# A third conditioning buffer, taken from the ring of weight blocks

**Trace summary.** The page is one execution under the profiler, slowest core; times in us unless marked ns, Lnnn a source line. Parts: engine busy times, 40 slices in busy tenths (PEclk is TensorE's granted clock), DMA queues, the critical chain, the costliest instruction groups (busy, mean ns, idle before and its releaser), DMA issues.

```text
span 2536.6 us, 36597 instructions
## 1 busy us (share of the span) xinstructions
PE 2418.4 (95%) x14933; PEld 2181.6 (86%) x14933; DVE 1893.9 (75%) x2099; ACT 1163.9 (46%) x1507; POOL 174.7 (7%) x119
## 2 busy tenths in 40 slices
PE   2599999999999999999999999999999999999997
PEld 2599987888989989989979998888898998998986
DVE  7889897878977787878777568868797555555556
ACT  0364475545533534434436446655544353443442
POOL 0002100010011011011010020001001101101001
PEclk9999999999999999999999999999999999999999
DMA  9998577887898898898865535778688656656653
GB/s 389 374 335 287 162 249 243 294 290 258 286 323 320 277 331 301 305 315 295 292 233 158 167 110 178 228 256 300 249 290 291 187 186 192 184 189 192 183 190 109
DMA packets 176396, 634.02 MB, mean 250 GB/s; under 512 B 20236, under 2 KB 20964, under 8 KB 174948
## 3 DMA queue, kind: packets, MB, share of 16 engines
q1 hardware_dynamic: 171648, 614.80, 71.7%
q0 software_dynamic: 3008, 16.32, 1.7%
q10 hardware_dynamic: 1572, 0.56, 0.1%
HBM read 629.50 MB, written 2.10 MB: 249 GB/s over the span
## 4 chain that ended last, share of the span: by engine, by line
PE 85%; DVE 7%; DMA 4%; issue 1%; ACT 1%; SPq 0%; DVEq 0%; ACTq 0%
PE PB L1554 42%; PE PB L1563 29%; PE PB L1522 8%; DMA ADR<-in_w_ada 2%; DMA RAW<-in_w_ada 2%; PE PB L1536 1%; DVE ACC L925 1%; DVE WL L1024 1%; DVE ACC L1015 1%; PE PB L1597 1%; PE PB L1456 1%; DVE CV L1197 1%; PE PB L1463 1%; PE PB L1489 1%; SPq L483 0%
## 5 line engine op out<-in xcount | busy, mean ns | idle before, releaser
L1024 DVE TENSOR_TENSOR WL<-RAW,WH 128x1024 fp32r<-128x1024 f32 (+1 forms) x800 | 994.2, 1250 | 481.4 <-ACT WH L643 480.6
L643 ACT ACTIVATE WH<-RAW 128x1024 fp32r<-128x1024 f32 (+1 forms) x800 | 832.3, 1044 | 1117.0 <-PE PB L1554 537.9
L1563 PE MATMUL PB<-HTh,WH 128*128 128x256 f32 x2176 | 620.9, 285 | 0.0
L1563 PE MATMUL PB<-HTh,WL 128*128 128x256 f32 x2176 | 616.9, 284 | 0.0
L1563 PE MATMUL PB<-HTl,WH 128*128 128x256 f32 x2176 | 616.8, 283 | 0.0
L925 DVE SCALAR_TENSOR_TENSOR ACC<-ADR,CT,ACC 128x1024 f32<-128x1024 f32 x300 | 393.0, 1310 | 59.8 <-DMA ADR<-in_w_ada 57.8
L1563 PEld LDWEIGHTS PB<-HTl,WH 128*128 128x128 f32 x2176 | 418.7, 192 | 0.8 <-issue 0.5
L1563 PEld LDWEIGHTS PB<-HTh,WH 128*128 128x128 f32 x2176 | 418.6, 192 | 0.8 <-issue 0.5
L1563 PEld LDWEIGHTS PB<-HTh,WL 128*128 128x128 f32 x2176 | 418.6, 192 | 0.0
L1554 PE MATMUL PB<-WH,T2h 128*128 128x512 f32 x1208 | 374.4, 391 | 0.0
L1554 PE MATMUL PB<-WL,T2h 128*128 128x512 f32 x1208 | 372.1, 389 | 0.0
(11 more groups left out here) (288 smaller groups left out, 2124.3 us busy)
## 6 DMA issues: line engine op xcount, KB each, us to landing
RAW<-in_w SPq DMA_DIRECT2D x512, 512.0 KB, 4.6
ADR<-in_w_ada SPq DMA_DIRECT2D x320, 512.0 KB, 5.3
RAW<-in_w_in SPq DMA_DIRECT2D x192, 512.0 KB, 4.2
RAW<-in_w_ada SPq DMA_DIRECT2D x64, 512.0 KB, 15.8
RAW<-in_w_out SPq DMA_DIRECT2D x64, 512.0 KB, 5.9
RAW<-in_w_in SPq DMA_DIRECT2D x32, 264.0 KB, 2.8
GB<-in_b_ada POOLq DMA_DIRECT2D x8, 512.0 KB, 7.6
LNG<-in_ln_g POOLq DMA_DIRECT2D x4, 1024.0 KB, 7.6
```

The source lines that it names most:

```text
L643: act.activation(WH[:, wh_slot(layer, n), 0:w], RAW[:, k, 0:w], ACT.Copy).then_inc(hi_done.sem, 1)
L1024: tt(WL[:, k, 0:w], RAW[:, k, 0:w], WH[:, wh_slot(layer, n), 0:w].bitcast(F32), ALU.subtract).then_inc(lo_done.sem, 1)
L1563: ins = mm(dst, w[:, slot[w is WL], cols], a[:, kt, :], start=first and i == 0 and j % 2 == 0, stop=last and i == 2, skip_group_check=True)
```

**Old kernel.**

- median of 3 runs: 2537.58 us (2537.12 to 2540.77)
- profiled execution: 2538.42 us, span 2536.6 us
- TensorE busy: 2418.4 us (95%)
- VectorE busy: 1893.9 us (75%)
- ScalarE busy: 1163.9 us (46%)
- HBM traffic: 249 GB/s over the span
- `ADR` block of 512 KB, issue to landing: 5.3 us median
- weight block for `w1`, `w2`, issue to landing: 4.6 us median
- SyncE's wait for an add before an `ADR` load: 470.1 us in 237 waits, and 111.2 us in 20

**Computes.**

```
cond = silu(c)
for l in range(2):
    ada = cond @ w_ada[l] + b_ada[l]
    sh_m, sc_m, g_m, sh_f, sc_f, g_f = split(ada, 6)
    h = x * (1 + sc_m) + sh_m
    y = mixer(h @ w_in[l]) @ w_out[l]      # retention, HGRN2, Mamba-2 side by side
    x = layer_norm(ALPHA * x + (1 + g_m) * y)
    h = x * (1 + sc_f) + sh_f
    y = square(relu(h @ w1[l])) @ w2[l]
    x = layer_norm(ALPHA * x + (1 + g_f) * y)
```

**Modification.**

`ADR` gets a third buffer, and the ring of weights has nine slots in place of ten, so the memory stays the same. A block now waits for the add three before it. It stands behind the load for unit n + 5. A weight load waits for the unit nine before it. The prologue keeps its 16 slots: nine in the ring and seven beside it.

```diff
-RAW_SLOTS, W_SLOTS = 10, 6
+RAW_SLOTS, W_SLOTS, ADR_SLOTS = 9, 6, 3
...
-ADA_LAG = 6
+ADA_LAG = 5
...
-        ADR = sb("ADR", [P, 2, UW])
+        ADR = sb("ADR", [P, ADR_SLOTS, UW])
...
-        ada_in = [Signal(f"ada_in{i}", 16 * 96) for i in range(2)]
+        ada_in = [Signal(f"ada_in{i}") for i in range(ADR_SLOTS)]
...
+        def adr_slot(a):
+
+            return (a - 64) % ADR_SLOTS
+
         def ada_arrived(a):
 
-            return ada_in[a % 2].sem, 16 * ((a - 64) // 2 + 1)
+            return ada_in[adr_slot(a)].sem, 16 * ((a - 64) // ADR_SLOTS + 1)
...
-                if a >= 64 + 2:
-                    sp.wait_ge(ada_mac.sem, ada_added(a - 2))
+                if a >= 64 + ADR_SLOTS:
+                    sp.wait_ge(ada_mac.sem, ada_added(a - ADR_SLOTS))
                 row, col = ADA_SEQ[q] // 12 * D + k * P, ADA_SEQ[q] % 12 * UW
-                sp.dma_start(ADR[:, a % 2, :], w_ada_r[row:row + P, col:col + UW]).then_inc(ada_in[a % 2].sem, 16)
+                sp.dma_start(ADR[:, adr_slot(a), :], w_ada_r[row:row + P, col:col + UW]
+                             ).then_inc(ada_in[adr_slot(a)].sem, 16)
...
-                w = ADR[:, a % 2, :]
+                w = ADR[:, adr_slot(a), :]
```

**Predicted.** The prediction took TensorE to set the pace where the change acts, in layer 0. Gains of 1.06 + 1.0 + 1.9 + 1.7 = 5.7 us, cut to four fifths, gave 2537.6 - 4.6 = 2533.0 us, range 2528 to 2539 us.

**After the run.** Run time stayed within half a per cent, down by 0.41%.

The changed kernel takes 2527.57 us (median of 5 runs, 2526.22 to 2529.52) against 2537.58 us (median of 5 runs, 2536.26 to 2540.77). The ratio is 0.9959, with a 95% interval of 0.9947 to 0.997: faster by 10.0 us. The profiled execution has a span of 2526.3 us; that of the kernel before had 2536.6 us.

What follows compares the result with a forecast made beforehand.

Steps and rivals of the forecast that it cites:

- Faster, by late blocks that hold up VectorE and then TensorE: Layer 0: most of VectorE's 57.8 us of block waits go, nearly all hidden; 4.6 us reach the end.
- the ceiling of 5.7 us: Most that could reach TensorE in layer 0: 1.06 + 1.0 + 1.9 + 1.7 us, before a cut to four fifths.
- the term for passes 1 and 2 (units 16 to 47 of layer 0): From 160 to 214 us: at most TensorE's idle 1.06 us, plus about 1.0 us in the head-group work behind it.
- perhaps as much again: Head-group work behind the stretch from 160 to 214 us: a further gain, entered as 1.0 us.
- "Hidden behind the split weights that stand ready": Layer 0: split weights ready ahead of TensorE cover nearly all of the adds' 57.8 us of waits for blocks.
- The retention scores: From 450 to 463 us: TensorE's 1.9 us wait for scores VectorE masks late, plus 1.7 us from a 0.87 clock.
- Four fifths, because the DMA engines were nearly full: At DMA share 0.90 to 0.92, more blocks at once each land later, so 5.7 us is cut to 4.6 us.
- The shorter ring as the way to a slower kernel: Nine slots lengthen ScalarE's 22.6 us output-projection weight waits until split weights run out: about 2543 us; slower by over 0.2%, 0.14.

**Why the prediction was right in its direction and wrong in its size.**

**The main cause** is the third buffer itself. With it a conditioning block is asked for when the add three before has been done, not two, and its way from memory no longer stands between one add and the next. With the buffer alone taken back, and the ring still at nine slots, the kernel took 2541.2 us against 2527.6 us. With three buffers and the blocks one unit later in the list it took 2527.5 us: with them, that part of the change is worth nothing that can be measured.

**Faster, by late blocks that hold up VectorE and then TensorE:** forecast, and so it is, at single places. The forecast took the 57.8 us that VectorE's adds wait for blocks as what would mostly go, nearly all of it without effect. They fell to 9.6 us, and 10.0 us reached the end. But their sum is no measure: with three buffers and the blocks one unit later in the list the adds waited 85.2 + 5.1 = 90.3 us for blocks, and the kernel was as fast as the changed one. What counts is whether a late add falls where TensorE needs it, or holds up the weight loads behind it.

**The size:** 4.6 us was forecast, with 2528 us as the lower end, and 10.0 us came, 2527.57 us. The step that failed is the ceiling of 5.7 us, and in it first the term for passes 1 and 2 (units 16 to 47 of layer 0), 1.06 us of TensorE's idle time and, as a guess, "perhaps as much again". From the first unit of pass 2 to the first of pass 4 the change saved 3.9 us (111.8 to 107.9 us). Two things were left out of that term. The clock behind the idle moments was not read, though it had been for the retention scores: 0.75 over 3 us and 0.81 over 5 us, 1.7 us. And the way the delay took was another one. The ceiling also put the rest of the kernel at nothing, where 1.5 and 1.9 us came.

**"Hidden behind the split weights that stand ready":** the forecast took the adds' waits to be covered by the weight blocks that are copied and split ahead of TensorE. This step failed as well. The weights stand in the same ordered list of loads as the blocks, so a block that SyncE could not yet ask for held up the weight load behind it. ScalarE then waited 3.43 and 1.47 us for weights, the evictions of pass 1 came late behind those copies, and TensorE waited for its banks. The Trainium skill says in "Perfetto Trace Analysis", section "Tensor Engine Instruction (MATMUL, LD_WEIGHTS)", that ScalarE and VectorE are strictly first in, first out; the trace agrees, as the eviction starts at 203.86 us, right behind the copy of 202.90 us. With two buffers and the weights put ahead of the blocks, ScalarE's waits for these weights fell from 57.5 to 10.3 us, so the list does make them late; the kernel still took 2544.8 us, as its blocks came later. The buffer is what feeds this delay: with the third one alone taken back, these waits rose from 2.8 to 57.5 us. With three buffers and the weight loads made to wait for the add two before, the kernel took 2527.4 us, but ScalarE then waited only 0.8 us for weights between 200 and 320 us. So how much of the 3.9 us came by the list and how much by the adds directly is not shown.

**The retention scores:** the wait and the lowered clock in pass 6 were priced at 1.9 + 1.7 = 3.6 us. This term was right: set side by side matmul by matmul, the changed kernel gains 3.8 us between 430 and 463 us of the kernel before, and the wait is gone. It returned as 3.1 us when the late vectors alone were put back on two buffers. Passes 4 to 7 as a whole gained only 3.0 us, as the changed kernel's granted clock was 0.66 from 413 to 418 us, where the kernel before had 1.00. Three other kernels in which these blocks have three buffers don't show that fall, and take 186.5 us there and not 188.1 us.

**Four fifths, because the DMA engines were nearly full:** the forecast cut its gain by a fifth, as more blocks at once would each land later. That is not borne out. From 160 to 214 us the engines had a share of 0.92 and moved 327 GB/s; in the same work they now have 0.94 and move 354 GB/s, and a block's median landing only went from 5.3 to 5.6 us. A share of 0.92 left room for 8% more bytes.

**The shorter ring as the way to a slower kernel:** the price is real. With nine slots in place of ten and nothing else changed the time is 2544.8 us against 2538.1 us, 1.0026 of the time before (1.0012 to 1.004), near the 2543 us that was given. The way there is another one. ScalarE's waits for output-projection weights, which were to grow, are 25.2 us then against 22.6 us before, but the adds' waits for blocks are 127.1 us against 57.8 us: a block stands behind a weight load, and that load now waits for a later unit. In the changed kernel ScalarE's waits fell to 11.3 us: with three buffers SyncE waits 170.6 us for adds and not 581.3 us, so weight loads leave earlier even from a shorter ring.

**What was not forecast at all:** 1.5 us ahead of pass 2 and 1.9 us after the transposes of pass 7. The 1.5 us come from TensorE's clock in pass 0. Until some 111 us the kernel before starts eight matmuls in 1.87 us (from 106.74 to 108.61 us), and only then in 0.95 us; the changed kernel does the latter from 108.17 us on, after a wait of the same length. The granted clock's column reads 1.00 for both, but in four of the other kernels it shows the rise from 0.50 to 1.00 with the same change of rate. Whether the earlier rise belongs to the buffers is open. Three of four kernels that began with two buffers started the last 96 matmuls of pass 0 at 143.3 to 143.4 us, the fourth at 141.6 us; the four that began with three did so at 140.6 to 141.7 us. The Trainium skill says in "TensorE: Matmul & The Clock Gate", section "What's actually happening", that one and the same kernel shows different numbers of slow matmuls at its start from run to run. The fourth kernel agrees with that: its early blocks follow the very rule of one of the other three, which came 1.8 us later.

Of the 1.9 us, 0.8 us lie in pass 8, where the kernel before had TensorE wait 0.54 us for a gate vector's last add. Another 1.9 us were gained in layer 1 and 0.8 us lost on the way there. In layer 1 the change acts too, as 64 of the 320 blocks are added there, in units 80 to 195, and not all in layer 0. But the first of these adds starts at 1583.5 us, and 1.0 us of the gain lies between 1527 and 1534 us, where the kernel before had a granted clock of 0.66 over 5 us and the changed kernel 1.00 in the same work. Why the clock fell there is open.

**Left open:** whether the parts add up. The third buffer was worth 6.3 us for the first four vectors and 2.9 us for the others, 9.2 us, and 13.6 us for all; the runs with two buffers scatter too much to say that these differ. One and the same rule for the early blocks gave 115.6 us in passes 2 and 3 in one profile and 120.4 us in another, where TensorE stood 6.6 us and then ran 7 us at a clock of 0.57. The parts in this section are read from one profile of each kernel. Three buffers with all ten slots were not tried, as the memory is 3.5 KB short in each partition.

**What to carry to other kernels.**

Where a side stream's block can be asked for only when an earlier one is used up, count its landing time against the time that the buffers leave for it. Where the adds of the changed kernel are in time, from 100 to 200 us, one starts every 2.6 us (median) and takes 1.3 us. By these numbers two buffers leave an estimated 2 x 2.6 - 1.3 = 3.9 us for a landing of 5.3 us, and three leave 6.5 us. Then one more buffer can be worth more than a slot of the deep ring beside it: here 17.3 us against 6.7 us, with the blocks at the same place in the list. An engine that waits in a shared list of loads delays what stands behind it, so follow such a wait into the other streams and into the next work of the engines in order. And to price a short wait of TensorE, read the granted clock of the microseconds after it: here 1.06 us of idle time in pass 2 was followed by a lower clock that cost 1.7 us.

**What the runs showed that was not expected.**

The third buffer also took away most of the scatter. The kernel before ran from 2533.5 to 2543.2 us in 29 runs, the one with nine slots and two buffers from 2536.4 to 2550.2 us in 11. Three kernels with three buffers throughout (the changed one, the one with its blocks a unit later in the list, and the one whose weight loads wait for the add two before) stayed within 2526.2 to 2529.5 us in 15 runs. Late blocks as such are not the source, as the second of the three has its adds wait 90.3 us for them. That small delays decide whether TensorE has to wait, and that the clock then makes more of it, would fit, but no run tests it.
